# A four-layer diffusion backbone on eight cores: context copies placed in the last block's norm, latent sums split in halves, attention divisions placed ahead of the pooling's sums

## The edit

Four things move. For layers 1 to 3, the copies of context queries (two) and keys out of PSUM leave stage A and stand inside norm 2 of the layer before: one between the block's square and its logarithm, one behind its exponential, the keys behind the second of eight parts of `hT`. For the same layers the first two latent sums (keys, first queries) are split by token block: the halves of block 1 stand ahead of TensorE's wait for block 2. In all layers the first windows of the pooling start at step 4 of the plan in place of step 0, which puts the first division ahead of them. In layers 1 to 3 the coefficients of `coef_mid` are computed behind the last context division (384) in place of ahead of stage B.

```diff
--- before.py
+++ after.py
@@ -21,6 +21,7 @@
 HALF_PAIRS = (14, 8)
 ACC = (0, 1, 3)
 EARLY = ((0, 'a'), (0, 'g'), (1, 'a'))
+FIRST = (('k', 0), ('q', 0))
 
 V_BMOD = 0
 V_PSC = 192
@@ -245,7 +246,8 @@
             extra.setdefault(step, []).append(what)
             return step
 
-        free = 0
+
+        free = 4
         pools = []
         for n, (g, i) in enumerate(pieces):
             if n == 0:
@@ -635,6 +637,17 @@
             def hrhs(k, a, b):
                 return hT[:, k, a:b]
 
+
+            def q_half(l, kind, c, h):
+                s = next(x[4] for x in plan.A[l] if x[:4] == (kind, c, 'S', 0))
+                w = rw(('wq', l)) if kind == 'q' else wkv_of(l)
+                e.wait_ge(S.hA, (l - 1, 2, 1 + h, 7))
+                ringed(('wq' if kind == 'q' else 'wkv', l))
+                claim((2 * s + h,), (S.evict, (l, kind, c, 'S')))
+                for kk in range(8):
+                    m = e.op.matmul(ps[:, 2 * s + h, :], w[:, kk, c * 128:(c + 1) * 128], hT[:, kk, 512 + h * 512:1024 + h * 512], kk == 0, kk == 7)
+                return m
+
             def h_ready(l, sg):
                 if l == 0:
                     e.wait_ge(S.h0P if sg == 'P' else S.h0S, 7)
@@ -648,8 +661,13 @@
                     if k == 1:
                         continue
                     if k == 0:
+                        if l and (kind, c, sg) == (*FIRST[0], 'S'):
+                            for kd, cc in FIRST:
+                                q_half(l, kd, cc, 0)
                         h_ready(l, sg)
-                        if kind == 'q' and sg == 'P':
+                        if l and sg == 'S' and (kind, c) in FIRST:
+                            q_half(l, kind, c, 1).then_inc(*S.proj.up((l, kind, c, 'S')))
+                        elif kind == 'q' and sg == 'P':
                             for b in range(2):
                                 if l == 0 or (c, 'ag'[b]) not in EARLY:
                                     q_context(l, c, b)
@@ -892,6 +910,15 @@
 
 
         def scalar_program(e):
+            def context_out(l, kind, c):
+                s = next(x[4] for x in plan.A[l] if x[:4] == (kind, c, 'P', 0))
+                e.wait_ge(S.proj, (l, kind, c, 'P'))
+                if kind == 'q':
+                    e.op.copy(qT[:, 2 * c:2 * c + 2, 0:512], ps[:, 2 * s:2 * s + 2, :]).then_inc(*S.evict.up((l, kind, c, 'P')))
+                else:
+                    e.op.copy(kT[0:64, 0, 0:512], ps[0:64, 2 * s, :])
+                    e.op.copy(kT[64:128, 1, 0:512], ps[64:128, 2 * s, :]).then_inc(*S.evict.up((l, kind, c, 'P')))
+
             def stage_a(l):
                 slot = {}
                 for kind, c, sg, k, s in plan.A[l]:
@@ -902,7 +929,8 @@
                         if kind == 'pp':
                             pool_in(l, c, 0, 2 * s)
                             continue
-                        e.wait_ge(S.proj, (l, kind, c, sg))
+                        if sg == 'S' or kind == 'kvp':
+                            e.wait_ge(S.proj, (l, kind, c, sg))
                         if kind in 'qk' and sg == 'S':
                             n = rope_set(kind, c)
                             if kind == 'q' and c:
@@ -910,11 +938,9 @@
                                 e.wait_ge(S.rope, (l, 'k', 0, 1, 2) if c == 1 else (l, 'q', c - 2, 1, 2))
                             e.op.copy(q32[n][0], ps[:, 2 * s, :])
                             e.op.copy(q32[n][1], ps[:, 2 * s + 1, :]).then_inc(*S.evict.up((l, kind, c, sg)))
-                        elif kind == 'q':
-                            e.op.copy(qT[:, 2 * c:2 * c + 2, 0:512], ps[:, 2 * s:2 * s + 2, :]).then_inc(*S.evict.up((l, kind, c, sg)))
-                        elif kind == 'k':
-                            e.op.copy(kT[0:64, 0, 0:512], ps[0:64, 2 * s, :])
-                            e.op.copy(kT[64:128, 1, 0:512], ps[64:128, 2 * s, :]).then_inc(*S.evict.up((l, kind, c, sg)))
+                        elif kind in 'qk':
+                            if l == 0:
+                                context_out(l, kind, c)
                         elif kind == 'vs':
                             pv8 = flat(s).rearrange("p (a b) -> p a b", a=8)
                             e.wait_ge(S.vones, (l, 0))
@@ -967,11 +993,16 @@
                     e.wait_ge(S.norm, (l, which, tb - 1, 7))
                 e.op.activation(lnm[:], ps[:, sb0, :], AF.Identity, scale=1.0 / D).then_inc(*S.mean.up((l, which, tb, 'm')))
                 e.op.activation(lnq[:], ps[:, sb0, :], AF.Square, scale=1.0 / D).then_inc(*S.mean.up((l, which, tb)))
+                beside = which == 2 and tb == 2 and l + 1 < DEPTH
+                if beside:
+                    context_out(l + 1, 'q', 0)
                 e.wait_ge(S.ones, 'eps')
                 e.wait_ge(S.var, (l, which, tb))
                 e.op.activation(lnq[:], lnq[:], AF.Ln, bias=epst[:]).then_inc(*S.rstd.up((l, which, tb, 'ln')))
                 e.wait_ge(S.rstd, (l, which, tb, 'ln'))
                 e.op.activation(lnq[:], lnq[:], AF.Exp, scale=-0.5).then_inc(*S.rstd.up((l, which, tb)))
+                if beside:
+                    context_out(l + 1, 'q', 1)
 
             def tail(l, which, tb, c):
                 cond = 0 if tb == 0 else 1
@@ -1000,6 +1031,8 @@
                         if c == 0:
                             head(l, which, tb)
                         tail(l, which, tb, c)
+                        if which == 2 and (tb, c) == (2, 1) and l + 1 < DEPTH:
+                            context_out(l + 1, 'k', 0)
 
             def stage_u(l):
                 def silu(j, sg):
@@ -1202,6 +1235,8 @@
                 for what, args in plan.B[l]:
                     if what == 'norm':
                         normalise_q(l, args[0], args[1][0])
+                        if l and args[1][0] == 384:
+                            coef_mid(l)
                     elif what == 'copy':
                         attention_out(l, args[1][0])
                     elif what == 'win':
@@ -1298,8 +1333,6 @@
                 e.op.tensor_scalar(hT[:, c, 512:1536], xT[:, c, 512:1536], cf(0, K_A1, 1, c), cf(0, K_B1, 1, c), ALU.mult, ALU.add).then_inc(*S.h0S.up(c))
             for l in range(DEPTH):
                 stage_a(l)
-                if l:
-                    coef_mid(l)
                 stage_b(l)
                 if l == 0:
                     coef_mid(l)
```

## The program it belongs to

```python
h = x * (1.0 + sc1) + sh1
q, k, v, p = _project(h, w_in)           # 512 | 128 | 128 | 512 columns
attn = attend(q, k, v)                   # windowed GQA; rotary on latent q and k; a sink in the softmax
pool = _pool_mixer(p, w_pool, pool_scale)  # centred means over 2, 4, 8, 16 positions, then a linear map
mix = jnp.concatenate([attn, pool], axis=-1) @ w_out
x = _layer_norm(DEEPNORM_ALPHA * x + g1 * mix, ln1_g, ln1_b)
h = x * (1.0 + sc2) + sh2
ff = _conv_ffn(h, w_up, conv_w, conv_b, w_down)
x = _layer_norm(DEEPNORM_ALPHA * x + g2 * ff, ln2_g, ln2_b)
```

## Baseline

| | |
|---|---|
| time, median of 3 | 2376.64 us |
| the profiled execution's own time | 2377.12 us |
| its span, slowest core | 2375.6 us |
| TensorE (PE) busy | 2135.8 us, 90% |
| VectorE (DVE) busy | 1484.1 us, 62% |
| ScalarE (ACT) busy | 1176.7 us, 50% |
| GpSimd (POOL) busy | 650.8 us, 27% |
| chain that ended last | PE 71%, ACT 11%, DVE 9%, issue 5%, DMA 3% |

### One profiled run, no edit

The page is one execution under the profiler, slowest core; times in us unless marked ns, Lnnn a source line. Parts: engine busy times, 40 slices in busy tenths (PEclk is TensorE's granted clock), DMA queues, the critical chain, the costliest instruction groups (busy, mean ns, idle before and its releaser), DMA issues.

```text
span 2375.6 us, 35844 instructions; the slowest of 8 cores (2369.0 to 2375.6 us)
## 1 busy us (share of the span) xinstructions
PE 2135.8 (90%) x12544; PEld 1021.2 (43%) x12544; DVE 1484.1 (62%) x2166; ACT 1176.7 (50%) x1554; POOL 650.8 (27%) x526
## 2 busy tenths in 40 slices
PE   1889799999889989999988979999998897999994
PEld 0454344444345434444434434444444443444441
DVE  0565877266765687527577487734766658762757
ACT  1266645034747755305565775412464676540453
POOL 0001544023500344203250054311323015330224
PEclk9899899999989999999999999999999999999997
DMA  9745264445131046535322026544514012222102
GB/s 193 146 75 90 38 116 89 83 80 96 25 59 19 2 83 111 92 66 93 55 48 37 19 36 99 92 86 74 95 21 81 4 19 54 50 50 54 36 1 107
DMA packets 35216, 158.86 MB, mean 67 GB/s; under 512 B 5600, under 2 KB 10976, under 8 KB 20192
## 3 DMA queue, kind: packets, MB, share of 16 engines
q0 software_dynamic: 23200, 140.03, 34.2%
q1 hardware_dynamic: 11840, 16.53, 2.1%
HBM read 288.18 MB, written 8.39 MB: 125 GB/s over the span
## 4 chain that ended last, share of the span: by engine, by line
PE 71%; ACT 11%; DVE 9%; issue 5%; DMA 3%; DVEq 0%; POOL 0%; ACTq 0%; SPq 0%; POOLq 0%
PE ps L632 41%; PE ps L821 10%; PE ps L781 7%; PE ps L740 3%; DVE xT L1220 3%; PE ps L709 2%; DMA ring<-w_q 2%; ACT ybf L994 2%; ACT hT L983 2%; ACT U L961 2%; DVE xT L1254 2%; ACT ysq L995 2%; PE ps L688 1%; PE ps L623 1%; PE ps L723 1%
## 5 line engine op out<-in xcount | busy, mean ns | idle before, releaser
L632 PE MATMUL ps<-hT,ring 128*128 128x512 bf16 x3168 | 712.5, 384 | 45.2 <-DVE U L1277 43.3
L632 PEld LDWEIGHTS ps<-hT,ring 128*128 128x128 bf16 x3168 | 312.9, 99 | 435.4 <-issue 73.8
L1275 DVE SCALAR_TENSOR_TENSOR U<-ps,vecs,U 128x510 f32<-128x510 f32 (+1 forms) x352 | 356.0, 1011 | 196.5 <-ACT U L1025 133.8
L575 POOL TENSOR_TENSOR U<-U 128x512 bf16<-128x512 f32 (+1 forms) x176 | 318.8, 1811 | 561.0 <-ACT U L1009 514.3
L1025 ACT ACTIVATE U<-ps,vecs 128x512 f32<-128x512 f32 (+1 forms) x176 | 174.2, 990 | 497.8 <-PE ps L821 338.7
L781 PE MATMUL ps<-U,ring 128*128 128x512 bf16 x1536 | 368.8, 386 | 16.1 <-DVE modsT L1061 11.7
L1277 DVE SCALAR_TENSOR_TENSOR U<-ps,vecs,U 128x510 f32<-128x510 f32 (+1 forms) x352 | 357.5, 1016 | 37.0 <-DVE U L1275 0.5
L584 POOL TENSOR_SCALAR xT<-xT,vecs 128x512 f32<-128x512 f32 x192 | 245.7, 1285 | 393.2 <-ACT hT L983 341.0
L821 PE MATMUL ps<-hT,ring 128*128 128x512 bf16 x1408 | 318.2, 379 | 0.0
L632 PE MATMUL ps<-U,ring 128*128 128x512 bf16 x1344 | 290.7, 379 | 0.0
L1030 ACT ACTIVATE U<-ps,vecs 128x512 f32<-128x512 f32 (+1 forms) x176 | 174.0, 989 | 201.3 <-PE ps L632 133.0
(11 more groups left out here) (108 smaller groups left out, 1762.9 us busy)
## 6 DMA issues: line engine op xcount, KB each, us to landing
ring<-w_mod POOLq DMA_DIRECT2D x48, 1024.0 KB, 10.4
ring<-w_up POOLq DMA_DIRECT2D x44, 1024.0 KB, 10.7
ring<-w_dn POOLq DMA_DIRECT2D x16, 896.0 KB, 9.4
ring<-w_out POOLq DMA_DIRECT2D x8, 1024.0 KB, 12.9
ring<-w_dn POOLq DMA_DIRECT2D x8, 1024.0 KB, 10.3
xT<-x_in SPq DMA_DIRECT2D x6, 1024.0 KB, 20.3
y<-xT SPq DMA_DIRECT2D x24, 256.0 KB, 2.1
ring<-w_q POOLq DMA_DIRECT2D x4, 1024.0 KB, 15.6
```

Source lines behind the costliest of these rows:

```text
L575: e.op.tensor_tensor(mT[:, j if j < 14 else j - 14, c0:c0 + n], ta[:, 0:n], tg[:, 0:n], ALU.mult).then_inc(*S.gated.up((l, j, sg)))
L632: m = e.op.matmul(ps[:, 2 * s + h, :], lhs[k], rhs(k, c0 + h * 512, c0 + (h + 1) * 512), k == 0, k == len(lhs) - 1)
L1275: e.op.scalar_tensor_tensor(tv[:, :, 1:L], sv[:, :, 0:L - 1], vcol(cw), tv[:, :, 1:L], ALU.mult, ALU.add).then_inc(*S.conv.up((l, j, sg, a ...
```

## Timing with the edit

New time over old: 0.9933, so faster.

The changed kernel takes 2360.57 us (median; 2359.87 to 2360.82) against 2376.64 us: a ratio of 0.9933, 95% interval 0.9909 to 0.9957. It is faster, by 16 us, half of the 32 us that the prediction put down. Runs in which one die ran visibly slower are left out of all times and ratios here.

The account below looks back on a forecast made before the run. The prediction took TensorE, busy 90% of the span, to bound the kernel. It summed 2376.6 - 20 (crossings) - 12 (attention) to about 2345 us, with 2327 to 2362 us in 8 of 10 cases.

Parts of the forecast that it names:

- 20 us at the crossings between layers: Three crossings into later layers: first rotation 5 to 7.7 us earlier in each, 15 to 23 us, say 20 us.
- 12 us in attention: Attention, four layers: divisions put first return about half of TensorE's 23.4 us of waits on divisions and copies.
- some 3 us: Crossing: TensorE, done with 24 matmuls at 1797, waits this long for the norm, which ends at 1800.0 us before.
- the last term: Crossing, after the norm: TensorE does the two remaining halves in 3.6 us, by 1803.7.
- the later end of the forecast's range: Crossing: first rotation at 1807 us, of 1804.4 to 1807, if the clock falls in the 3 us wait.
- delay later copies a little: Attention: the pooling sums displaced by the divisions must still be done and hold later copies slightly; no separate size given.
- The way to a slower kernel that the forecast named: Crossings and attention: copies lengthen the norm about 3 us per crossing, clock drops, displaced sums stall later divisions; near 2386 us.

## Looking back

### Why the prediction was half right

The forecast added two gains, 20 us at the crossings between layers and 12 us in attention; 16 us came. The main cause of the outcome: three crossings got 19.6 us shorter, and moving twelve small coefficient operations on VectorE lost about 9 us of attention again; the windows' new place (the pooling's sums, put behind the first division) gave about 3.4 us. With 0.9 us that attention in its old order gained behind the shorter crossings, this is the 4.7 us that attention lost.

**The crossings: right.** The prediction put the first rotation 5 to 7.7 us earlier in each crossing, 20 us in all. Measured: 12.5, 12.9 and 12.5 us became 6.1 each, 19.6 us. The parts held too: ScalarE's copies went into gaps, TensorE waited 3.39 us (foreseen: some 3 us), and with the crossing changes alone the kernel took 2355.7 to 2359.2 us. Only the last term was too small: the remaining 16 matmuls were put at 3.6 us and took 5.30, at a mean granted clock of 0.68; the later end of the forecast's range had allowed for a fall of the clock. With the copies alone, and the two sums left whole, the kernel took about 2366 us: without halves TensorE waits 7.0 us and then has all 32 matmuls to do.

**Attention: the step that failed.** The prediction read TensorE's 23.4 us of waiting for divisions and copies as waiting for an order, expected half of it, 12 us, back from putting the divisions first, let the displaced sums "delay later copies a little", and put nothing down for the coefficients, which the change moves too. The divisions did come sooner, but the wait stayed at 23.4 us and attention grew by 4.7 us over four layers. A bank is not free when its sums are divided: for one head group of two it is freed by the copy behind the division and the turn. VectorE after, layer 3 (start, duration), with the TensorE matmuls that waited:

```profile
1820.87 0.23 DVE L1219 TENSOR_TENSOR den<-ps,sinkE 128x4 f32<-128x4 f32 x2 [1.38 <-PE ps L741]
...
1822.18 0.71 DVE L1171 TENSOR_TENSOR U<-U 128x542 f32<-128x542 f32 x1
1823.00 2.34 DVE L1177 TENSOR_TENSOR U<-U 128x538 f32<-128x538 f32 x3
...
1826.56 0.68 DVE L1232 CAST U<-ps 128x512 bf16<-128x512 f32 x1
...
1835.25 0.16 DVE L1108 TENSOR_SCALAR coef<-modsT 128x8 f32<-128x8 f32 x1
...
1836.95 0.69 DVE L1232 CAST U<-ps 128x512 bf16<-128x512 f32 x1
...
1827.38 0.60 PE L741 MATMUL ps<-U 128*128 128x65 bf16 x8 [2.90 <-DVE U L1232]
...
1837.79 0.60 PE L741 MATMUL ps<-U 128*128 128x65 bf16 x8 [3.02 <-DVE U L1232]
1838.20 1.90 PE L758 MATMUL ps<-hT,ring 128*128 128x512 bf16 x4
1839.89 0.63 PE L727 MATMUL ps<-U 128*128 128x512 bf16 x1
...
1841.12 0.41 PE L741 MATMUL ps<-U 128*128 128x65 bf16 x8
```

The first division starts 4.2 us after the first score (1816.66) in place of 8.7 (1843.40 - 1834.7). But four of the pooling's sums (1822.18 to 1825.34) and the second division stand between it and the first copy, and TensorE waits 2.90 us for that copy. The coefficients fill 1835.25 to 1836.95, directly ahead of the third copy, and TensorE waits 3.02 us for that. Before the first division VectorE stands idle for 1.38 us, a place that would have taken most of their 1.7 us.

They had it in the run in which they alone were put back, layer 3:

```profile
1814.73 0.17 DVE L1108 TENSOR_SCALAR coef<-modsT 128x8 f32<-128x8 f32 x1
...
1816.45 0.23 DVE L1219 TENSOR_TENSOR den<-ps,sinkE 128x4 f32<-128x4 f32 x2
...
1822.97 0.51 PE L741 MATMUL ps<-U 128*128 128x65 bf16 x8 [3.16 <-DVE U L1232]
...
1831.66 0.40 PE L741 MATMUL ps<-U 128*128 128x65 bf16 x8 [1.30 <-DVE U L1232]
1831.90 1.03 PE L758 MATMUL ps<-hT,ring 128*128 128x512 bf16 x4
1832.76 0.38 PE L727 MATMUL ps<-U 128*128 128x512 bf16 x1
...
1833.41 0.41 PE L741 MATMUL ps<-U 128*128 128x65 bf16 x8
```

The first division comes 4.5 us after the first score (1811.99), 0.25 later than with the coefficients moved, and the first wait is 3.16 us, 0.26 more. The second wait is 1.30 us, 1.72 less. And TensorE does the same instructions from the end of that wait to the next group of values in 1.75 us (1833.41 - 1831.66) in place of 3.33 (1841.12 - 1837.79), 1.58 less, as its clock did not fall. Sum: 0.26 - 1.72 - 1.58 = -3.04 us; the medians over cores show 3.0 to 3.1 us for each of layers 1 to 3, 9.1 in all. That run took 2353.2 and 2353.8 us against 2360.6 for the full change: 7 us of the whole time, the slowest core's, where the sum of the stages gives 9.

**The windows.** Against the run with the new crossings and the old order in attention (78.4 to 78.5 us in layers 1 to 3, 83.3 in layer 0), step 4 for the windows alone gives 76.7 to 76.8 and 85.0: 1.7 to 1.8 us less in three layers, 1.8 more in layer 0, about 3.4 us less in all. Putting the divisions ahead does pay, then, but less than a third of what was forecast. The loss in layer 0 is the least sure of these, as its cores spread from 82.9 to 87.9 us with the old order and from 84.5 to 86.6 with the new; its cause was not tried apart. On the slowest cores TensorE's waits for ScalarE ahead of the modulation's matmuls grew there from 0.2 to 1.9 us.

**Why the order can give little.** Busy time of each engine in the context part of layer 3's attention, from the end of the last rotation to the end of the third copy before, and in a stretch of like length after:

```profile
1837.50:1857.40 19.90, 13.53 (x112) 6.99 (x110) 16.27 (x49) 11.23 (x14) 0.00 (x0) 0.83 0.22 44
...
1819.50:1839.10 19.60, 13.46 (x122) 7.46 (x122) 16.25 (x48) 11.10 (x14) 0.00 (x0) 0.88 0.24 51
```

The columns are length, then PE, PEld, DVE, ACT and POOL busy, the granted clock and DMA. VectorE is busy 16.3 us where TensorE needs 13.5: here VectorE is the longer of the two, and idle for only 3.6 us (19.9 - 16.3). While the same work stays in the stretch, an order can give back no more than that. The 12 us of the forecast are 3 us a layer, most of that idle time; the best order tried gave 1.7 to 1.8 us. The full change's order gave nothing and moved the wait to another semaphore. Pushing the windows out by two steps more, with the coefficients behind the last context copy, was worse: ScalarE's next pool copy was then held 5.87 us and attention took 83 to 84 us, 2370.7 to 2377.0 us in all. With the later pool projections pushed out as well the kernel took 2352.6 to 2356.1 us, no less than with the coefficients alone put back. What of that last gain is the windows' and what the coefficients' was not separated.

The way to a slower kernel that the forecast named, the copies lengthening the norm, did not come: norm 2 took no longer (its stages sum to 319.4 us over four layers, 320.5 before).

### What to carry to other kernels

Before putting down a wait as a matter of order, add up what the engine waited for has to do in that stretch: its idle time there is all that a new order can give back, and here the forecast had asked for most of it. When work is moved within an engine's order, look at what it now stands ahead of, and which buffer that frees; the best place is one where that engine is shown idle. A reused buffer ties three engines' orders together, so delayed readers must be matched by delayed writers.

### What the runs showed of the hardware that was not expected

A wait can cost as much again in clock. The granted clock of TensorE in the full change, waiting (1834.8 to 1837.7) and just behind the 3.02 us wait, and in the run with the coefficients put back behind its 1.30 us wait (columns as above):

```profile
1834.80:1837.70 2.90, 0.00 (x0) 0.00 (x0) 2.48 (x16) 1.38 (x2) 0.00 (x0) 0.99 0.00 0
1837.80:1841.10 3.30, 3.30 (x15) 1.45 (x16) 1.22 (x3) 0.00 (x0) 0.00 (x0) 0.51 0.00 0
...
1831.66:1833.41 1.75, 1.75 (x16) 0.93 (x17) 1.23 (x3) 0.11 (x1) 0.00 (x0) 1.00 0.00 0
```

Behind the longer wait the clock is 0.51 of 2.4 GHz, its lower level of 1.2 GHz; behind the shorter one it is 1.00. In this wait the record still shows 0.99; in the 9.57 us wait of the kernel before it shows 0.71 on average. Four matmuls of 512 columns start 0.42 us apart at the one level (1839.89 - 1838.20 over four) and 0.215 at the other (1832.76 - 1831.90 over four). The Trainium skill, "TensorE: Matmul & The Clock Gate", section "Wait — 56ns, not 53.3ns?", gives 426.7 and 215.7 ns for that spacing; the trace agrees. So 1.72 us less waiting here was worth 3.3 us (1.72 + 1.58), in layers 2 and 3 on all eight cores and in layer 1 on five.

The length of the wait does not decide it alone. In the kernel before, layer 3, eight matmuls of one shape run at full speed (0.40 us) behind 3.32 us of waiting, and slowly (0.60) behind the next wait, of 1.45 us. In the crossing into layer 3 the same wait was followed by the same 16 matmuls in 5.30 us (full change), in 6.31 (crossing changes alone) and in 3.61 (windows, coefficients and pool projections all later):

```profile
1844.93 0.40 PE L723 MATMUL ps<-U 128*128 128x65 bf16 x8 [3.32 <-DVE U L1193]
...
1847.65 0.60 PE L723 MATMUL ps<-U 128*128 128x65 bf16 x8 [1.45 <-DVE U L1199]
...
1787.69 6.31 PE L648 MATMUL ps<-hT,ring 128*128 128x512 bf16 x16 [3.39 <-ACT hT L1014]
...
1786.06 3.61 PE L648 MATMUL ps<-hT,ring 128*128 128x512 bf16 x16 [3.38 <-ACT hT L1014]
```

Even within one execution of the full change the crossing into layer 1, behind a wait of 3.5 us on every core, took 5.2 us on three cores, 6.1 on three and 7.0 on two. On the first three the 3.02 us wait in layer 1's attention was followed by the faster 1.75 us, and that attention took 78.2 us in place of the 79.7 to 79.9 of the other five. So a difference of 1 us in one crossing says nothing of the change.
